# Splitting each row block of a conditioning matrix into four DMA transfers of 4 KiB rows

## The chip, the cores and the metric

The kernel runs on one core of one Trainium2 chip. The metric is the device time of one execution in microseconds (us); three runs give a median. A profile of one further execution is read beside them. Engines are named PE (TensorE), DVE (VectorE), ACT (ScalarE), POOL (GpSimd) and SP (SyncE); the core has 16 DMA engines that all queues share.

## The reference

The kernel computes one layer of a decoder trunk for 256 tokens of width 2048, everything in float32. A conditioning vector `c` of 2048 values gives six modulation vectors, and these scale, shift and gate the two halves of the layer:

```python
cond = jax.nn.silu(c)
mod = (cond @ w_mod[l] + b_mod[l]).reshape(b, N_MOD, 1, D_MODEL)   # w_mod: 2048 x 12288
h = adaln(x, norm1_g[l], mod[:, 0], mod[:, 1])
mix = hybrid_mixer(h, w_in[l], w_out[l], ...)        # four groups of heads, one output projection
x = x + mod[:, 2] * mix
h = adaln(x, norm2_g[l], mod[:, 3], mod[:, 4])
x = x + mod[:, 5] * grouped_moe(h, ...)              # 16 experts, top 2
return rmsnorm(x, final_g)
```

## The kernel before

The program has two stages. The **trunk** (up to about 545 us) computes the modulation, the input projection, the four mixers (convolution A, windowed attention B, state space C, stick-breaking attention D) and the output projection. The **expert stage** (to the end) streams 16 experts of 12 chunks, 2 MB each, through eight buffers of SBUF and multiplies the tokens with them.

All weights of the trunk are items of one list (`stream`). SP issues those that PE reads, in order: `cols` and `first` in the first 150 us, then the halves of the groups of `w_in` (`("g", g, half)`, 1024 rows by 512 columns, so rows of 2048 B) and of `w_out` (`("wo", n4, half)`, also rows of 2048 B), each of 2 MB (a little less for one group) into slot 0 or 1, as soon as PE is done with what was there. From `("wo", 1, 1)` on, SP also issues the first expert chunks (rows of 8192 B) between the halves of `w_out`, by `CHUNKS_BEHIND`.

Columns 0 to 4095 of `w_mod` (shift and scale of the first half) come as `cols`. The other 8192 columns are the 32 items `("mod", r, k)`, with r = 1 or 2 (4096 columns) and k = 0 to 15 (128 rows). They are called row blocks here and numbered 0 to 31. They don't go through PE: in `modulate`, DVE multiplies a block with the 128 values of `cond` that belong to its rows and adds it to an accumulator, 128 x 4096 elements in one instruction (L1321). Blocks use slots 2 and 3 in turn, so there are two in flight at most. POOL issues them in its own queue: for each it waits until DVE has used the block two before it (`mod_used`), then issues the transfer (L504). DVE waits on `mod_full[number % 2]` in `arrived`.

DVE's order of work is written out by hand in `DVE_STEPS`: ("mods", n) means the next n row blocks, and between them stand DVE's parts of the mixers ("D1", "D2", "CV", "C1", "B1", "X" and others), on which PE waits in its own order (`STEPS`). Five blocks come ahead of ("D1", 0), whose result PE reads at L900. Two blocks (22 and 23) come right before ("B1", 1) is finished, which PE reads at L976. PE reads `w_out` at L1063, and the finished accumulators in the steps "M" and "G" (L998 to L1009). ACT loads `x` a second time at L680, 2 MB in rows of 8192 B, by a queue of its own.

The queues in the profile are q1 (SP), q0 (POOL, "software_dynamic") and q10 (ACT).

Of the kernel before, what the change touches and what calls it, by code (L numbers as in the profile page):

```python
# [20 lines left out]
P = 128  # L21
# [7 lines left out]
SLOT = 4096  # L29
# [82 lines left out]
def trunk(nc, x, c, w_mod, b_mod, norm1_g, norm2_g, w_in, w_out, conv_a_w, gn_a, attn_sinks, gn_b,  # L112
# [3 lines left out]
    with ctx:  # L116
# [4 lines left out]
        def at(start, *shape):  # L121
            n = int(np.prod(shape))
            a = mem[:, start:start + n]
            if len(shape) == 2:
                a = a.rearrange("p (a b) -> p a b", b=shape[1])
            elif len(shape) == 3:
                a = a.rearrange("p (a b c) -> p a b c", b=shape[1], c=shape[2])
            return a
# [126 lines left out]
        def ev(name):  # L255
            if name not in sems:
                sems[name] = ctx.enter_context(nc.semaphore(name))
            return sems[name]
# [7 lines left out]
        mod_full = [ev("mod_full0"), ev("mod_full1")]  # L266
# [3 lines left out]
        mod_no = {it: n for n, it in enumerate(mods)}  # L270
# [15 lines left out]
        def last_in(slot, before):  # L286

            return max((n for n in range(before) if slot_of[n] == slot), default=None)

        def transfers(last, slot):  # L290

            return sum(2 if n < NFIRST else 1 for n in range(last + 1) if slot_of[n] == slot and ITEMS[n][0] != "mod")
# [9 lines left out]
        def used(it):  # L302

            if it[0] == "cols":
                return ev("cols_used"), 2 * it[1] + it[2] + 1
            return (mod_used, mod_no[it] + 1) if it[0] == "mod" else (proj_used, pe_no[it] + 1)

        def arrived(eng, it):
            n = where[it]
            if it[0] == "mod":  # L310
                eng.wait_ge(mod_full[mod_no[it] % 2], 16 * (mod_no[it] // 2 + 1))
                return at(slot_of[n] * SLOT, SLOT)
            eng.wait_ge(slot_full[slot_of[n]], 16 * transfers(n, slot_of[n]))
            return at(slot_of[n] * SLOT, SLOT)
# [148 lines left out]
        @block.gpsimd  # L463
        def _(pool):
            nc.gpsimd.memset(ident, 0.0)
            nc.gpsimd.memset(upper, 1.0)
            nc.gpsimd.memset(lower, 1.0)
            nc.gpsimd.memset(strict, 1.0)
            nc.gpsimd.memset(ones, 1.0).then_inc(ev("masks_filled"), 1)
            pool.wait_ge(ev("masks_filled"), 1)  # L470

            def select(m, op, fill, base, step, mult, name):

                nc.gpsimd.affine_select(out=m, in_=m, compare_op=op, fill=fill, base=base,
                                        pattern=[[step, m.shape[1]]], channel_multiplier=mult)\
                  .then_inc(ev(name), 1)

            select(ident, ALU.not_equal, 1.0, 0, -1, 1, "ident_ready")
            select(upper, ALU.is_ge, 0.0, 0, 1, -1, "masks_ready")
            select(lower, ALU.is_ge, 0.0, 0, -1, 1, "masks_ready")  # L480
            select(strict, ALU.is_gt, 0.0, 0, 1, -1, "masks_ready")

            nc.gpsimd.iota(dist, pattern=[[-1, SEQ]], base=P, channel_multiplier=1,
                           allow_small_or_imprecise_dtypes=True).then_inc(ev("dist_filled"), 1)
            pool.wait_ge(ev("dist_filled"), 1)
            select(dist, ALU.is_ge, BIG, P, -1, 1, "dist_cut")
            pool.wait_ge(ev("dist_cut"), 1)
            select(dist, ALU.is_gt, BIG, 0, 1, -1, "masks_ready")
            nc.gpsimd.iota(iota[:, 0:P], pattern=[[1, P]], base=0, channel_multiplier=0,
                           allow_small_or_imprecise_dtypes=True)  # L490
            nc.gpsimd.iota(iota_g[:, 0:P], pattern=[[0, 2], [1, XH]], base=0, channel_multiplier=0,
                           allow_small_or_imprecise_dtypes=True)
            nc.gpsimd.iota(iota_g[:, P:], pattern=[[0, 4], [1, XT]], base=XH, channel_multiplier=0,
                           allow_small_or_imprecise_dtypes=True).then_inc(ev("masks_ready"), 1)

            nc.gpsimd.memset(acc[1], 0.0).then_inc(ev("acc_zeroed1"), 1)
            nc.gpsimd.memset(acc[2], 0.0).then_inc(ev("acc_zeroed2"), 1)

            pool.wait_ge(slot_full[slot_of[NFIRST - 1]], 16 * transfers(NFIRST - 1, slot_of[NFIRST - 1]))
            for it in mods:  # L500
                _, r, k = it
                slot = slot_of[where[it]]
                pool.wait_ge(*used(ITEMS[last_in(slot, where[it])]))
                nc.gpsimd.dma_start(at(slot * SLOT, SLOT), w_mod[0, k * P:(k + 1) * P, r * 4096:(r + 1) * 4096])\  # L504
                  .then_inc(mod_full[mod_no[it] % 2], 16)

            pool.wait_ge(ev("x1_ready"), 4)
            nc.gpsimd.tensor_copy(xacc, x1).then_inc(ev("xacc_ready"), 1)
# [251 lines left out]
        def _(pe):  # L760
# [22 lines left out]
            def first_groups(k):  # L783

                pe.wait_ge(ev("h1_ready"), k + 1)
                w = arrived(pe, ("first", k // 2))[:, 0:2 * FIRSTW].rearrange("p (k n) -> p k n", k=2)[:, k % 2, :]
                wq = w[:, FIRST_B + 8:]
                mm(bank(7)[:, 0:SEQ], w[:, P:2 * P], h1T[:, k, :], start=(k == 0), stop=False,
                   skip_group_check=True)
                mm(bank(6)[:, 0:SEQ], w[:, 0:P], h1T[:, k, :], start=False, stop=False, skip_group_check=True)  # L790
                for t in range(NT):
                    mm(bank(7 - t)[:, SEQ:SEQ + P + 8], h1T[:, k, t * P:(t + 1) * P],
                       w[:, 2 * P:3 * P + 8], start=False, stop=(k == KT - 1), skip_group_check=True)
                for t in range(NT):
                    mm(bank(4 + t), h1T[:, k, t * P:(t + 1) * P], wq[:, 2 * GW:3 * GW],
                       start=(k == 0), stop=(k == KT - 1))
                for m in range(8):

                    if m == 4 and k % 2 == 1 and k < KT - 1:
                        sum_cols(k // 2 + 1)  # L800
                    ins = mm(ps[:, m * SEQ:(m + 1) * SEQ], wq[:, m * P:(m + 1) * P], h1T[:, k, :],  # L801
                             start=(k == 0 and m % 2 == 0), stop=(k == KT - 1 and m % 2 == 1), skip_group_check=True)
                if k % 2 == 1:
                    ins.then_inc(proj_used, 1)
# [19 lines left out]
            def group(g, half):  # L824

                if half == 0:

                    pe.wait_ge(ev("group_out"), {G_XS: 1, G_BC: 2, G_BQ: 5, G_Z: 6, G_AB: 7, G_AC: 8, G_AX: 9}[g])
                w = arrived(pe, ("g", g, half))
                two = bank(pair(g), 2)  # L830
                nt = tiles(g)
                w = w[:, 0:8 * P * nt].rearrange("p (k n) -> p k n", n=P * nt)

                for kk in range(8):
                    for m in range(nt):
                        k = 8 * half + kk
                        ins = mm(two[:, m * SEQ:(m + 1) * SEQ], w[:, kk, m * P:(m + 1) * P], h1T[:, k, :],  # L837
                                 start=(k == 0 and m % 2 == 0), stop=(k == KT - 1 and (m % 2 == 1 or m == nt - 1)),
                                 skip_group_check=True)
                ins.then_inc(proj_used, 1)  # L840
# [451 lines left out]
        def _(dve):  # L1292
# [20 lines left out]
            def modulate(it):  # L1313

                _, r, k = it
                w = arrived(dve, it)
                if k == 0:
                    dve.wait_ge(ev(f"bias_in{r}"), 16)
                else:
                    dve.wait_ge(mod_used, mod_no[it])  # L1320
                V.scalar_tensor_tensor(acc[r], w, cond[:, k:k + 1], acc[r], ALU.mult, ALU.add).then_inc(mod_used, 1)  # L1321
# [519 lines left out]
```

## Time and profile before

| what | us |
|---|---|
| median of 3 runs | 1524.31 |
| lowest, highest | 1521.26, 1526.64 |
| profiled execution, whole time | 1522.19 |
| its span, first to last instruction | 1520.0 |
| PE busy | 1412.7 |
| DVE busy | 567.2 |
| wait of DVE for row blocks (L1321), 10 times | 31.0 |
| wait of PE in the trunk after 140 us, largest two | 4.0 and 2.9 |

The span is the profiled execution's own time less 2.19 us around it. Times of the profile are counted from the first instruction. A granted clock of 1.00 is TensorE's full 2.4 GHz, 0.50 is 1.2 GHz, and a value between them is a mean over a stretch with both.

### The profile page before, as it was taken

The page shows a single profiled execution, that of the slowest core. Times are in us where ns is not written, and L with a number is a line of the kernel's source. Part 1 is how long each engine was busy: PE and PEld are TensorE (multiplying, and loading weights), DVE is VectorE, ACT ScalarE, POOL GpSimd, SP SyncE. Part 2 cuts the span into 40 slices and gives each one's busy share as a digit, 9 for nine tenths or more (in the row PEclk, how much of TensorE's full clock was granted, in tenths as well). Part 3 has the DMA queues.
Part 4 walks back from the last instruction along what each step waited for, and adds up shares of the span by engine and source line. Part 5 has one row for each costly group of instructions (what it writes and reads, how often), then busy time and mean ns, then how long its engine had stood idle before and what let it go on. Part 6 is the DMA issues. An engine that isn't in the chain of part 4 may idle for free.

```text
span 1520.0 us, 15322 instructions
## 1 busy us (share of the span) xinstructions
PE 1412.7 (93%) x6676; PEld 717.0 (47%) x6676; DVE 567.2 (37%) x784; ACT 160.9 (11%) x261; POOL 31.2 (2%) x54
## 2 busy tenths in 40 slices
PE   4989989999999999999989889889999999999995
PEld 3766878888634555335324224224323532532431
DVE  4777488777863034222121122121112212212114
ACT  3000333111100112001001001000000100100102
POOL 2000000000000000000000000000000000000000
PEclk9999999999999999999999999999999999999998
DMA  9999978989799549999999999999999999999993
GB/s 340 370 364 373 359 308 306 377 319 357 290 414 383 205 191 381 422 419 420 420 420 421 420 420 420 421 420 420 421 420 421 402 421 420 420 420 420 420 402 132
DMA packets 120739, 573.66 MB, mean 377 GB/s; under 512 B 6686, under 2 KB 43690, under 8 KB 66730
## 3 DMA queue, kind: packets, MB, share of 16 engines
q1 hardware_dynamic: 113560, 499.28, 81.9%
q0 software_dynamic: 4608, 67.11, 10.9%
q10 hardware_dynamic: 2452, 5.43, 1.0%
q8 instruction: 105, 1.72, 0.5%
q14 instruction: 14, 0.11, 0.0%
HBM read 569.71 MB, written 2.10 MB: 376 GB/s over the span
## 4 chain that ended last, share of the span: by engine, by line
PE 63%; DMA 27%; DVE 7%; issue 1%; ACT 1%; SPq 1%; ACTq 0%; DVEq 0%; POOLq 0%
PE ps L1150 19%; DMA mem<-in_moe_w_up 12%; PE ps L1181 11%; PE ps L837 8%; DMA mem<-in_moe_w_gate 7%; PE ps L1063 6%; DMA mem<-in_w_mod 6%; PE ps L1098 6%; DVE mem L1355 3%; PE ps L1118 2%; PE ps L1159 2%; DMA mem<-in_w_out 2%; DVE mem L1321 1%; DVE mem L1303 1%; PE ps L1185 1%
## 5 line engine op out<-in xcount | busy, mean ns | idle before, releaser
L1150 PE MATMUL ps<-mem 128*64 128x512 f32 x2048 | 455.4, 595 | 32.9 <-DMA mem<-in_moe_w_up 22.8
L1150 PEld LDWEIGHTS ps<-mem 128*64 128x64 f32 x2048 | 141.2, 137 | 334.7 <-issue 334.5
L1303 DVE TENSOR_TENSOR mem<-mem,ps 128x1024 f32<-128x1024 f32 (+1 forms) x100 | 100.9, 1038 | 418.1 <-ACT mem L721 250.9
L1181 PE MATMUL ps<-mem 128*64 128x512 f32 x1024 | 230.2, 597 | 11.3 <-ACT mem L724 6.6
L837 PE MATMUL ps<-mem 128*128 128x256 f32 x864 | 189.6, 380 | 1.1 <-ACT mem L555 1.1
L837 PEld LDWEIGHTS ps<-mem 128*128 128x128 f32 x864 | 163.3, 190 | 24.9 <-ACT mem L555 1.5
L1303 DVE TENSOR_TENSOR mem<-ps,mem 128x512 f32<-128x512 f32 (+4 forms) x103 | 58.1, 603 | 297.5 <-PE ps L1181 129.9
L1321 DVE SCALAR_TENSOR_TENSOR mem<-mem 128x4096 f32<-128x4096 f32 x32 | 143.4, 4482 | 31.8 <-DMA mem<-in_w_mod 31.0
L1181 PEld LDWEIGHTS ps<-mem 128*64 128x64 f32 x1024 | 69.3, 137 | 150.0 <-issue 149.8
L1063 PE MATMUL ps<-mem 128*128 128x512 f32 x256 | 113.4, 601 | 2.9 <-DMA mem<-in_w_out 2.9
L1355 DVE SCALAR_TENSOR_TENSOR mem<-mem 128x512 f32<-128x512 f32 x120 | 90.2, 752 | 4.8 <-DVE mem L1355 0.5
L721 ACT ACTIVATE mem<-ps 128x512 f32<-128x512 f32 x16 | 9.6, 597 | 749.3 <-PE ps L1150 643.5
L1098 PE MATMUL ps<-mem 128*128 128x192 f32 (+1 forms) x512 | 86.8, 325 | 0.0
L1098 PEld LDWEIGHTS ps<-mem 128*128 128x128 f32 x512 | 80.3, 196 | 13.5 <-issue 13.0
L1063 PEld LDWEIGHTS ps<-mem 128*128 128x128 f32 x256 | 48.7, 192 | 63.1 <-issue 63.0
L1303 DVE TENSOR_TENSOR mem<-mem 128x384 f32<-128x384 f32 (+9 forms) x123 | 61.9, 532 | 8.1 <-ACT mem L604 3.1
L1118 PE MATMUL ps<-mem 64*128 64x512 f32 x256 | 63.3, 614 | 0.8 <-DVE mem L1303 0.8
L801 PE MATMUL ps<-mem 128*128 128x256 f32 x256 | 62.3, 394 | 0.0
L801 PEld LDWEIGHTS ps<-mem 128*128 128x128 f32 x256 | 49.4, 195 | 13.5 <-issue 7.7
L1658 DVE COPY mem<-ps 128x512 f32<-128x512 f32 x16 | 11.1, 691 | 102.8 <-PE ps L1107 102.8
L1118 PEld LDWEIGHTS ps<-mem 64*128 64x128 f32 x256 | 22.1, 186 | 41.7 <-issue 39.7
L706 ACT ACTIVATE mem<-ps,mem 128x192 f32<-128x192 f32 (+1 forms) x64 | 26.8, 499 | 67.0 <-PE ps L1098 67.0
(262 smaller groups left out, 677.9 us busy)
## 6 DMA issues: line engine op xcount, KB each, us to landing
mem<-in_moe_w_gate SPq DMA_DIRECT2D x64, 2048.0 KB, 28.3
mem<-in_moe_w_up SPq DMA_DIRECT2D x64, 2048.0 KB, 27.3
mem<-in_moe_w_down SPq DMA_DIRECT2D x64, 2048.0 KB, 27.7
mem<-in_w_mod POOLq DMA_DIRECT2D x32, 2048.0 KB, 10.8
mem<-in_w_mod SPq DMA_DIRECT2D x32, 1024.0 KB, 12.6
mem<-in_w_in SPq DMA_DIRECT2D x12, 2048.0 KB, 15.1
mem<-in_w_out SPq DMA_DIRECT2D x8, 2048.0 KB, 11.5
mem<-in_w_in SPq DMA_DIRECT2D x8, 1544.0 KB, 10.3
```

Source lines behind the costliest of these rows:

```text
L706: ins = nc.scalar.activation(o, x, ACT.Identity, scale=a2[:, kt:kt + 1], bias=sh2[:, kt:kt + 1])
L801: ins = mm(ps[:, m * SEQ:(m + 1) * SEQ], wq[:, m * P:(m + 1) * P], h1T[:, k, :], start=(k == 0 and m % 2 == 0), stop=(k == KT - 1 and m % ...
L837: ins = mm(two[:, m * SEQ:(m + 1) * SEQ], w[:, kk, m * P:(m + 1) * P], h1T[:, k, :], start=(k == 0 and m % 2 == 0), stop=(k == KT - 1 and ...
L1063: ins = mm(bank(2 * (n % 2) + t), yT[:, kt, t * P:(t + 1) * P], w[:, kk, :], start=(half == 0 and kk == 0), stop=(half == 1 and kk == 7))
L1098: ins = mm(o[:, c], x1[:, t, feature(kt)], pos1h[:, t, c], start=(t == 0), stop=(t == NT - 1))
L1118: ins = mm(bank(b + 2 * h + t), pgT[e % 2][rows, t, :], y_sb[rows, 512 * p:512 * p + 512], start=True, stop=not full)
L1150: ins = mm(bank(own(e) + m)[XH * hf:XH * hf + XH, :], xg[e % 2][:, kt, 0:XH], ws[m][:, kk, hf * 512:(hf + 1) * 512], start=(kt == 0), stop ...
L1159: ins = mm(bank(own(e) + 2)[XT * c4:XT * c4 + XT, :], xg[e % 2][:, kt, XH:CAP], ws[c4 // 2][:, kk, (c4 % 2) * 512:(c4 % 2 + 1) * 512], sta ...
L1181: ins = mm(bank(own(e) + 1 + q)[XH * h:XH * h + XH, :], hidT[:, f, 0:XH], w[:, f % 2, c0:c0 + 512], start=(f == 0), stop=(f == 7))
L1303: return V.tensor_tensor(o, a, b, op)
L1321: V.scalar_tensor_tensor(acc[r], w, cond[:, k:k + 1], acc[r], ALU.mult, ALU.add).then_inc(mod_used, 1)
L1355: ins = V.scalar_tensor_tensor(a, w[:, r, :], cond[:, k:k + 1], a, ALU.mult, ALU.add)
```

## The change

Each row block is loaded by four transfers, one after another in the same queue, each of 128 rows by 1024 columns. A row of a transfer is then 4096 B in place of 16384 B. The four add 64 to the semaphore in place of 16, and DVE waits for all four. The bytes, buffers, order and all other instructions stay as they are.

```diff
             if it[0] == "mod":
-                eng.wait_ge(mod_full[mod_no[it] % 2], 16 * (mod_no[it] // 2 + 1))
+                eng.wait_ge(mod_full[mod_no[it] % 2], 64 * (mod_no[it] // 2 + 1))
                 return at(slot_of[n] * SLOT, SLOT)
...
                 pool.wait_ge(*used(ITEMS[last_in(slot, where[it])]))
-                nc.gpsimd.dma_start(at(slot * SLOT, SLOT), w_mod[0, k * P:(k + 1) * P, r * 4096:(r + 1) * 4096])\
-                  .then_inc(mod_full[mod_no[it] % 2], 16)
+                for q in range(4):
+                    c0 = r * 4096 + q * 1024
+                    nc.gpsimd.dma_start(at(slot * SLOT + q * 1024, 1024), w_mod[0, k * P:(k + 1) * P, c0:c0 + 1024])\
+                      .then_inc(mod_full[mod_no[it] % 2], 16)
```

## Rows read from the trace of the kernel before

**Rows 1.** The page: span, the queue of POOL, shares of the chain.
```profile
span 1520.0 us, 15322 instructions
...
q0 software_dynamic: 4608, 67.11, 10.9%
...
PE 63%; DMA 27%; DVE 7%; issue 1%; ACT 1%; SPq 1%; ACTq 0%; DVEq 0%; POOLq 0%
```

**Rows 2.** Windows in the expert stage: stretch, its length, then busy time by engine.
```profile
770.00:1000.00 230.00, 205.06 (x964) 79.73 (x966) 46.95 (x73) 13.99 (x28) 0.00 (x0) 1.00 1.01 420
```

**Rows 3.** Waits of PE, 140 to 545 us: total, times, longest.
```profile
PE ps L900 <- DVE mem L1303: 4.0, 1, 4.0
PE ps L1063 <- DMA mem<-in_w_out: 2.9, 1, 2.9
PE ps L779 <- DVE mem L1355: 2.7, 1, 2.7
...
PE ps L976 <- DVE mem L1303: 1.2, 1, 1.2
```

**Rows 4.** Timeline, first row blocks: start, us, what, idle time before it.
```profile
150.12 1.21 POOL L504 DMA_DIRECT2D mem<-in_w_mod  x2 [138.40 <-PE ps L801]
...
161.01 4.49 DVE L1321 SCALAR_TENSOR_TENSOR mem<-mem 128x4096 f32<-128x4096 f32 x1 [12.12 <-DMA mem<-in_w_mod]
...
189.68 4.48 DVE L1321 SCALAR_TENSOR_TENSOR mem<-mem 128x4096 f32<-128x4096 f32 x1 [2.47 <-DMA mem<-in_w_mod]
...
197.22 2.08 PE L900 MATMUL ps<-mem 128*128 128x512 f32 x2 [4.02 <-DVE mem L1303]
```

**Rows 5.** Landing times: one uncontended row block (256 us), one w_out half (409 us).
```profile
DMA to landing us min/median/max: 7.7/7.7/7.7
...
DMA to landing us min/median/max: 25.9/25.9/25.9
```

**Rows 6.** The DMA view, 428 to 432 us, q0 beside q1: packets, MB, share.
```profile
GB/s 287 901 737 512 348 492 0 61 737 655 512 410 655 0 61 737 553 512 594 492 0 61 737 553 696 410 492 0 61 737 553 696 410 492 0 82 717 553 717 389
...
q0 software_dynamic: 93, 1.52, 89.8%
q1 hardware_dynamic: 88, 0.18, 11.7%
```

**Rows 7.** The DMA view, 422 to 426 us: q10 beside q1.
```profile
q10 hardware_dynamic: 162, 1.33, 80.1%
q1 hardware_dynamic: 162, 0.33, 21.8%
```

**Rows 8.** The DMA view, 368 to 374 us: q0 nearly alone.
```profile
DMA packets 196, 2.57 MB, mean 428 GB/s; under 512 B 27, under 2 KB 27, under 8 KB 41
...
q0 software_dynamic: 171, 2.54, 99.4%
```

**Rows 9.** Windows of the trunk; the last three columns are clock, DMA share, GB/s.
```profile
197.00:203.00 6.00, 5.78 (x13) 3.35 (x14) 5.04 (x3) 0.00 (x0) 0.53 (x1) 0.72 1.05 431
...
435.00:450.00 15.00, 14.91 (x31) 6.59 (x32) 7.19 (x4) 0.00 (x0) 1.06 (x2) 0.89 1.03 417
...
144.00:150.00 6.00, 3.40 (x20) 3.11 (x21) 3.50 (x8) 0.00 (x0) 0.00 (x0) 1.00 1.05 386
```

**Rows 10.** The DMA view, 182 to 189 us: block 4 beside a w_in half.
```profile
q0 software_dynamic: 142, 2.10, 70.7%
q1 hardware_dynamic: 406, 0.83, 30.8%
```

**Rows 11.** Timeline, later row blocks and the PE work around them.
```profile
377.22 4.49 DVE L1321 SCALAR_TENSOR_TENSOR mem<-mem 128x4096 f32<-128x4096 f32 x1 [0.43 <-DMA mem<-in_w_mod]
...
435.09 15.67 PE L1063 MATMUL ps<-mem 128*128 128x512 f32 x32 [2.89 <-DMA mem<-in_w_out]
...
468.99 4.49 DVE L1321 SCALAR_TENSOR_TENSOR mem<-mem 128x4096 f32<-128x4096 f32 x1 [1.30 <-DMA mem<-in_w_mod]
...
481.28 1.08 PE L998 MATMUL ps<-mem 128*64 128x512 f32 x4
```

## The prediction

> **What bounds the kernel now.** I read the page first: the chain that ended last is mostly PE, with DMA behind it [rows 1]. The windows then say where each of the two rules. In the expert stage the DMA engines are full at 420 GB/s and PE is idle a tenth of the time [rows 2]; a stream of fixed bytes runs there, its buffers come free as PE starts on the experts, and so a microsecond lost or won by PE in the trunk moves the whole stage, and the end, by about a microsecond. The row blocks are all in the trunk. There PE sets the pace: its waits after 140 us are few, and the list of them is the place to look [rows 3]. Two of them hang on the transfers that the change touches. The 4.0 us at L900 is DVE being late with ("D1", 0) because five row blocks stand ahead of it, each waited for. The 2.9 us at L1063 is a half of w_out being late; it took 25.9 us from issue to landing, where a row block without company takes 7.7 us for as many bytes [rows 5]. A third, 1.2 us at L976, comes after blocks 22 and 23. DVE's 31.0 us of waits for row blocks are otherwise hidden: PE doesn't wait behind them.
>
> **What shares the DMA engines.** Why is w_out so slow? Between 428 and 432 us the POOL queue (packets of 16384 B) and SP's queue (2048 B) were served 93 and 88 packets: one for one, so the bytes went 8 to 1, 1.52 MB against 0.18 MB [rows 6]. The GB/s slices (0.1 us each) repeat about every 0.7 us, which is one large and one small packet of one engine (below: 0.61 + 0.085 us). ACT's queue with 8192 B against SP's shows the same, 162 and 162 packets [rows 7]. So the queue with larger packets takes the larger share. The Trainium skill (DMA: Bandwidth & Descriptors, Queues, rings and completion order) says that an engine round-robins between queues and drains a whole packet of some 9 to 17 descriptors from one before it switches; the round-robin is what the trace shows, the turn of many descriptors isn't, at the 0.7 us period of these rows. What that rule would make of the change is a rival below.
>
> **The change, step by step.**
>
> 1. *Shares.* With 4096 B packets, q0 against q1's 2048 B goes 2 to 1 in place of 8 to 1: q1 gets a third, some 137 GB/s in place of 47. Against 8192 B (expert chunks, x) q0 falls from two thirds to one third. Alone it keeps everything.
>
> 2. *Rate of the smaller packets.* 2048 B packets ran at 386 GB/s (144 to 150 us, [rows 9]), 8192 B at 420 [rows 2], 16384 B at 428 [rows 8]. Over 16 engines that is 85, 312 and 612 ns a packet; between the first two, 4096 B comes to 161 ns, an estimate, or 408 GB/s. A block of 2.10 MB then takes 5.1 us in place of 4.9: +0.2 us each.
>
> 3. *Issuing.* 96 more instructions on POOL. Two cost 1.21 us now [rows 4], so four are 2.1 to 2.4 us a block. POOL has nothing else to do between blocks, and a quarter of a block needs 1.25 us on the DMA engines, twice its issue, so the first quarter moves while the others are issued and the queue isn't dry: 0 is taken. Bounds: 0, and the whole 1.6 us by which the fourth is issued later. The fixed part of a transfer, 7.7 − 4.9 = 2.8 us, overlaps in a queue: from 161.01 to 189.68 DVE received four blocks, 7.2 us each [rows 4], less than the 7.7 that one needs alone, though some had company. I take 0 for the extra three; the bound is 2.8 us each in series (rival 1).
>
> 4. *Before L900.* The chain is block 0 landing (10.9 us after issue [rows 4]), DVE, block 2 landing, DVE, block 4 landing, DVE, D1, PE. Two buffers make it so: block 2 is issued when DVE has used block 0. Each of the three is 0.2 us longer by item 2. Block 4 has company: while its 2.10 MB moved, a w_in half moved 0.83 MB [rows 10]; at 2 to 1 it can take 1.05 MB, so 0.22 MB more ahead of block 4, 0.5 us at 419 GB/s. Blocks 0 and 2 have almost none. Sum 3 × 0.2 + 0.5 = 1.1, say **+1.2 us** with the start of block 4 waiting for block 3's tail. No cover: PE already waits here. Bounds +0.5 (shares alone) and, with the 1.6 us of item 3 on three blocks, +6.
>
> 5. *Before L976.* Block 23 landed 0.4 us after DVE had finished with 22 [rows 11]. The two come back to back with little company (q0 has 99% of the queue bytes [rows 8]), so 23 lands 2 × 0.2 us later, and PE waits 1.6 us in place of 1.2: **+0.4 us** (bounds 0.2 and 2).
>
> 6. *The rest of the blocks.* In the other places DVE waits for PE or for ACT soon after the block, or the block has been there for microseconds; a block beside a w_in half lands 1 to 2 us later and is hidden so. Late in the trunk the blocks fall behind the expert chunks: the last one, read by DVE at 468.99, can come 3 us later (a third of the bandwidth for its first half, not two thirds), done at 476.5; PE needs it at 481.28 [rows 11]. Cost 0; if it were over 7.8 us late, PE would wait.
>
> 7. *At L1063.* The half of w_out competes from about 413 us with the tail of block 26, blocks 27 and 28, and the second load of x, each 2.10 MB. Now it ends last, its final byte at about 433.5, 1.4 us ahead of its landing. With a third beside row blocks it gets some 0.7 MB in the five microseconds until x starts (before 0.25), then, 4 : 2 : 8 with row block and x, 0.06 MB a us as before, and a third again afterwards. I get its last byte at 431.8, with 1.0 MB of block 28 still to come: 1.7 us earlier, so PE waits 1.2 us in place of 2.9. A second gain hangs on it: after that wait the granted clock was 0.89 over 15 us, so at the lower level for a part of it, 15 × 0.11 = 1.7 us lost [rows 9], seen in the 15.67 us of the 32 matmuls [rows 11]. After the shorter wait of 2.7 us at L779 the window stays at 1.00 [rows 3, 9], so I take it that after 1.2 us the clock doesn't fall. Sum **−1.7 − 1.7 = −3.4 us**. Bounds: 0, and −2.9 − 1.7 = −4.6 us. The clock’s fall after L900 (0.72 from 197 us, [rows 9]) stays, as that wait gets longer.
>
> Sum: +1.2 + 0.4 − 3.4 = −1.8 us. The profiled execution, 1520.0 + 2.2 around it = 1522.2 us, becomes 1520.4; it stands 2.1 us below the median of the runs, and by that median the forecast is 1524.3 − 1.8 = **1522.5 us**.
>
> **Rivals.**
>
> *1. Slower: small transfers aren't hidden.* If each quarter keeps a part of its fixed 2.8 us to itself (issue, completion), every block lands later. L900 pays three times and L976 twice: 5 us for each us per block. With the gain at L1063 lost too, this passes +0.3% (4.6 us) from about 0.6 us per block on (5 × 0.6 + 1.6), or 1.3 us with the gain kept. With half a us for each of the three extra quarters it is +7.5 + 1.6 = 1533 us. For it: nothing in the trace of before shows four software transfers in a row. Against: blocks 0 and 1, item 3. The Trainium skill (DMA: Bandwidth & Descriptors, Anatomy of one DMA) gives each transfer from GpSimd some 2.0 us and its bytes at 436 GB/s, and advises 1 MiB or more; in series this would be 4 × 3.2 = 12.8 us in place of 6.8, an estimate, +6 us a block.
>
> *2. The turn is a whole group of descriptors.* If a quarter's packets of one engine go in one turn (8 × 4096 B against 2048 B), q0 keeps or raises its share, w_out isn't helped, and what is left is 5 × 0.2: +1.0 us, 1525.3. Against: one for one in [rows 6, 7]. The skill's rule named above would go this way.
>
> *3. The wait at L1063 vanishes whole*, its clock loss too, and L900 pays only item 2's part: −4.6 + 0.6 + 0.4 = −3.6 us, 1520.7; with nothing lost elsewhere −4.6, the edge of 0.3%.
>
> *4. The clock falls all the same* or w_out gains less than a microsecond: about +0.5 us, 1524.8.
>
> **How the numbers follow.** Forecast 0.45, rival 4 0.18, rival 2 0.10, rival 3 0.09, rival 1 0.18. The forecast, 2 and 4 and the milder half of 1 lie within 0.3%, which is about what a measurement of this kernel can tell from no change; rival 3 comes near its edge and may fall beyond it with the spread of runs (1521.3 to 1526.6), and is counted as faster. So faster 0.09, same 0.75, slower 0.16. The range runs from rival 3 with the spread, 1517.5, to a mild rival 1, 1530.
>
> **What the profile would show.** Right: q0 with 18432 packets; beside q1, equal counts of packets and bytes 2 to 1; the w_out half issued near 410 landing in 24 us or so; the wait at L1063 near 1.2 us and a clock of 1.00 after it; L900's wait near 5.2 us; the uncontended block at 7.9 us. Wrong: an uncontended block at 8.5 us or more (rival 1), bytes of q0 and q1 still 8 to 1 (rival 2), a clock of 0.89 after 435 us (rival 4), or a new wait of PE, at L998 above all.

## The result and the profile after

The change made the kernel slower by 0.37%: 1530.03 us (10 runs, 1524.19 to 1532.85) against 1524.47 us (10 runs, 1519.91 to 1527.34), ratio 1.0037 with an interval of 1.0023 to 1.0051. In time that is +5.6 us (3.5 to 7.8). The forecast was 1522.5. Of the three cases of the forecast (faster or slower by over 0.3%, or the same within it), "slower" came true, though the interval reaches inside 0.3%.

The profiled execution took 1532.22 us. Its page, beside [rows 1] (from line 504 on, a line of before stands two lines further down in the changed kernel):

```profile
span 1530.4 us, 15418 instructions
...
q0 software_dynamic: 18432, 67.12, 11.4%
...
L1323 DVE SCALAR_TENSOR_TENSOR mem<-mem 128x4096 f32<-128x4096 f32 x32 | 143.4, 4482 | 59.2 <-DMA mem<-in_w_mod 58.6
...
L506 POOL DMA_DIRECT2D mem<-in_w_mod x128 | 67.3, 533 | 389.4 <-DVE mem L1323 241.4
```

Four times the packets, as the change says. DVE's waits for row blocks went from 31.0 to 58.6 us. Whether that costs anything is read from PE's waits over the same stretch as [rows 3]:

```profile
PE ps L902 <- DVE mem L1305: 7.2, 1, 7.2
PE ps L1011 <- DVE mem L1323: 4.3, 1, 4.3
PE ps L936 <- DVE mem L1487: 2.5, 1, 2.5
PE ps L978 <- DVE mem L1305: 1.6, 1, 1.6
```

The wait of 2.9 us for w_out has gone whole; no wait for a DMA is left in the list. In its place stands one of 4.3 us at L1011 that before did not have. L902 had 4.0 us before, L978 1.2. L936 had 1.3, in a line of the same list of before that matters below:

```profile
PE ps L934 <- DVE mem L1485: 1.3, 1, 1.3
```

The half of w_out for which PE had waited (issued at 409 us before, at 418 us after) landed after 22.7 us instead of 25.9. A row block that has the DMA engines nearly to itself (issued at 261.8 us) landed 7.9 us after its first quarter was issued, as forecast, against 7.7 before.

The shares of the DMA engines, from the DMA view of 185 to 190 us (GB/s in slices of 0.125 us; then queue, packets, MB, share):

```profile
GB/s 393 410 393 475 311 508 377 442 344 475 344 459 377 410 377 442 344 475 311 475 344 410 410 410 393 459 360 475 344 475 311 492 328 459 328 459 311 410 393 459
...
q0 software_dynamic: 359, 1.29, 65.2%
q1 hardware_dynamic: 359, 0.74, 38.5%
```

One for one in packets, and so 2 to 1 in bytes: what the forecast said of shares holds. Equal counts alone would also come from equal turns of many packets, but the slices go up and down about every 0.25 us, which fits one packet of each queue in turn on one engine (0.16 + 0.085 us by item 2 of the forecast), as the 0.7 us of [rows 6] did. So the rule of the Trainium skill that the forecast was weighed against (DMA: Bandwidth & Descriptors, Queues, rings and completion order) isn't what this pair of queues shows.

**Where the time went.** I cut the trunk at the first matmul of a group of lines and took the starts from PE's timeline; a stage is the distance of two starts. L889, L934, L967 and L976 each run twice, and their second group is taken. Two more profiles, one of each kernel unchanged (before_again, 1528.01 us; after_again, 1528.99 us), show what repeats. Lines are those of before; us.

| stage | before | before_again | after | after_again |
|---|---|---|---|---|
| L837 to L889 (holds the wait at L900) | 55.06 | 57.03 | 58.79 | 55.17 |
| L889 to L934 | 77.27 | 77.26 | 78.40 | 78.59 |
| L934 to L967 | 81.07 | 81.08 | 82.61 | 82.58 |
| L967 to L976 | 16.77 | 16.69 | 17.24 | 17.01 |
| L976 to L989 | 34.76 | 34.76 | 34.76 | 34.76 |
| L989 to L1009, first | 22.16 | 20.29 | 17.38 | 17.43 |
| L1009, first to second | 29.60 | 33.41 | 33.97 | 34.10 |
| L1009, second, to L1087 | 68.20 | 68.20 | 70.38 | 70.39 |
| L1087 to the end | 971.51 | 971.36 | 971.34 | 970.88 |

Mean of the right pair less mean of the left: +0.9, +1.2, +1.5, +0.4, 0, −3.8, +2.5, +2.2 and −0.3, in sum +4.6 us, beside +5.6 by the medians. The first stage varies by up to 3.6 us within one kernel, so its +0.9 is not a finding; ahead of it the starts of the profiles differ by up to 3 us too. Ahead of L989, the others repeat within 0.3 us in each kernel. The two stages from L989 to the second L1009 repeat in the changed kernel, but not in the kernel before, where they add up to 51.76 and to 53.70 us (after: 51.35 and 51.53); their sum counts, −1.3 us by the means. The experts take the same time in all, so what the trunk loses comes through to the end whole.

Three groups of rows tell what the stages hold. PE's timeline (start, us, what, idle time before it), at the second and at the new wait:

```profile
302.72 2.90 PE L936 MATMUL ps<-mem 128*128 128x512 f32 x3 [2.45 <-DVE mem L1487]
...
488.68 1.93 PE L1011 MATMUL ps<-mem 128*32 128x512 f32 x8 [4.30 <-DVE mem L1323]
```

Windows behind these two waits, and between them behind the wait that has gone (third last column: the granted clock), with the same stretches of before under them (the one behind 435 us stands in [rows 9]):

```profile
296.00:330.00 34.00, 31.55 (x173) 25.88 (x172) 23.46 (x22) 4.80 (x5) 7.22 (x15) 0.95 0.76 285
...
435.00:450.00 15.00, 14.39 (x38) 6.80 (x38) 7.82 (x6) 2.35 (x2) 3.67 (x7) 1.00 1.04 404
...
485.00:500.00 15.00, 11.32 (x40) 5.19 (x41) 4.22 (x3) 3.44 (x7) 0.00 (x0) 0.77 1.03 407
```

```profile
296.00:330.00 34.00, 34.00 (x180) 29.10 (x181) 23.15 (x18) 3.41 (x4) 1.58 (x3) 1.00 0.85 331
...
485.00:500.00 15.00, 15.00 (x42) 6.58 (x41) 3.04 (x5) 0.94 (x4) 0.00 (x0) 1.00 0.89 353
```

So the clock is 1.00 behind 435 us (it was 0.89, [rows 9]), and below it, at the lower of its two levels for a part of the window, behind 296 and 485 us, where before has 1.00. Last, POOL's and DVE's timelines around the late blocks:

```profile
431.09 0.53 POOL L506 DMA_DIRECT2D mem<-in_w_mod  x1 [8.81 <-DVE mem L1323]
440.22 1.58 POOL L506 DMA_DIRECT2D mem<-in_w_mod  x3 [8.60 <-issue]
445.41 2.09 POOL L506 DMA_DIRECT2D mem<-in_w_mod  x4 [3.61 <-DVE mem L1323]
459.37 2.09 POOL L506 DMA_DIRECT2D mem<-in_w_mod  x4 [11.86 <-DVE mem L1323]
```

```profile
454.59 4.48 DVE L1323 SCALAR_TENSOR_TENSOR mem<-mem 128x4096 f32<-128x4096 f32 x1 [9.47 <-DMA mem<-in_w_mod]
...
475.57 4.49 DVE L1323 SCALAR_TENSOR_TENSOR mem<-mem 128x4096 f32<-128x4096 f32 x1 [9.45 <-DMA mem<-in_w_mod]
484.14 4.49 DVE L1323 SCALAR_TENSOR_TENSOR mem<-mem 128x4096 f32<-128x4096 f32 x1 [0.88 <-DMA mem<-in_w_mod]
```

POOL issues one quarter of block 28 and then nothing for 8.60 us, though it waits for no semaphore ("issue": the profile shows nothing that held it). Elsewhere the four of a block take 2.1 us, and the pauses within them are at most 0.5. This is not the small cost of more instructions that the forecast priced; it is one stop at one place. Block 28 is late by it, and with two buffers the blocks behind it are too.

### The profile page after: what moved, and what is told of

The parts are those of the page before. It is cut to its first block, busy times and chain, and to the rows that moved or that the text cites. A ratio compares the mean times of both kernels' runs of the same rounds, so it can differ in the third digit from the quotient of the medians.

```text
span 1530.4 us, 15418 instructions
## 1 busy us (share of the span) xinstructions
PE 1420.8 (93%) x6676; PEld 721.0 (47%) x6676; DVE 567.0 (37%) x784; ACT 161.1 (11%) x261; POOL 81.5 (5%) x150
## 4 chain that ended last, share of the span: by engine, by line
PE 57%; DMA 28%; DVE 9%; issue 3%; SPq 1%; ACT 1%; POOL 1%; ACTq 0%; DVEq 0%; POOLq 0%
PE ps L1152 19%; DMA mem<-in_moe_w_up 12%; PE ps L1183 11%; DMA mem<-in_w_mod 9%; DMA mem<-in_moe_w_gate 6%; PE ps L1100 6%; PE ps L839 5%; PE ps L1065 4%; DVE mem L1323 4%; DVE mem L1357 3%; PE ps L1120 2%; PE ps L1161 2%; DVE mem L1305 1%; PE ps L803 1%; PE ps L1187 1%
## 5 line engine op out<-in xcount | busy, mean ns | idle before, releaser
L839 PE MATMUL ps<-mem 128*128 128x256 f32 x864 | 189.6, 380 | 1.1 <-ACT mem L557 1.1
L1323 DVE SCALAR_TENSOR_TENSOR mem<-mem 128x4096 f32<-128x4096 f32 x32 | 143.4, 4482 | 59.2 <-DMA mem<-in_w_mod 58.6
L506 POOL DMA_DIRECT2D mem<-in_w_mod x128 | 67.3, 533 | 389.4 <-DVE mem L1323 241.4
L803 PE MATMUL ps<-mem 128*128 128x256 f32 x256 | 65.4, 408 | 0.0
```

What stands on the lines that cost most here:

```text
L506: nc.gpsimd.dma_start(at(slot * SLOT + q * 1024, 1024), w_mod[0, k * P:(k + 1) * P, c0:c0 + 1024])\
```

## The experiments

**One part of the blocks alone.** In these kernels only some of the 32 blocks go in quarters; the others go as before.

```
+        def split(m):
+            return m < 6             # split_0_5; others: 26 <= m <= 28, m >= 24,
+                                     # 12 <= m <= 14, m >= 6, m < 26
+        def mod_target(m):
+            return sum(64 if split(j) else 16 for j in range(m % 2, m + 1, 2))
...
-                for q in range(4):
-                    c0 = r * 4096 + q * 1024
+                n_parts = 4 if split(mod_no[it]) else 1
+                for q in range(n_parts):
+                    width = SLOT // n_parts
+                    c0 = r * 4096 + q * width
```

*split_0_5*, the six blocks ahead of L900:

> Only row blocks 0 to 5 come in four transfers of 1024 columns, all later ones whole as before. Theory (packets of 4096 B lose their place beside the other queues, each place pays for itself): the wait of PE before the D1 result (L900 before) is 7 us in place of 4.0, block 3 takes about 15 us to land in place of 11.7, the wait for w_out stays at 2.9 us with its clock loss, POOL shows no hole of 8 us; time about 1527.5, +3 us. Rival, my forecast: +1.2 us there. Rival that only the late part of the kernel costs: 1524.5, no change.

*split_26_28*, the three that compete with w_out:

> Only row blocks 26, 27 and 28, those beside the late half of w_out, come in four transfers. Theory: the wait for w_out is 0 in place of 2.9 us, the granted clock stays at 1.00 after it, nothing is lost at D1; POOL has no hole of 8 us between the quarters of block 28 (fewer than 113 transfers were issued before); the last row block is at most 2 us late, hidden. Time about 1520, -4.6 us. Rival (the hole in POOL's issue comes from the crowded DMA queues at this place and not from the number of transfers): hole of about 8 us again, a new wait of about 4 us at the step M2, time about 1525.

*split_12_14*, the three ahead of L934:

> Only row blocks 12, 13 and 14 in four transfers. Theory: the block 14 comes 1 to 2 us late for the C2 step, PE waits about 2.5 us there in place of 1.3, so the stretch up to C2 is 78.4 in place of 77.3 us, and the granted clock falls behind it (82.6 in place of 81.1 us up to B1); everything else as before. Rival: this loss needs the earlier blocks to be late too, and the stretches stay at 77.3 and 81.1.

*split_24_31*, all late ones:

> Row blocks 0 to 23 whole, 24 to 31 in four transfers. Theory: all stretches before M0 as in the kernel before (77.3, 81.1, 16.7 us), no hole, the w_out half at 435 us in time; from M0 to M2 48 to 50 us if nothing else of w_out is late, time about 1521. Rival, from the kernel with only 26 to 28 split (54.1 us there, with 4.7 us for the w_out half after next): what w_out gains at 435 us it loses at 470 us, since the expert chunks ahead of it in its own queue take their turn too; M0 to M2 about 52 to 54, time 1524 to 1526.

*split_6_31*, all but the first six:

> Row blocks 0 to 5 whole, 6 to 31 in four transfers: 110 transfers in all, so block 28 is reached after 94 of them and the whole kernel stays below the 113 at which the changed kernel stopped. Theory (the 8.7 us hole comes from the count): no hole within block 28, the last row block is read about 8 us earlier, no wait at M2 and no clock loss behind it; the stretch from M0 to M2 is 48 to 50 us in place of 51.5 and from M2 to the experts 68.2 in place of 70.4; D1 to C2 still loses 1.2 and C2 to B1 1.5 us. Time about 1524.5. Rival (place, not count): hole and M2 wait as in the changed kernel, 1529.

*split_0_25*, all but the last six:

> Row blocks 0 to 25 in four transfers, 26 to 31 whole. Theory (the 8.7 us hole in POOL's issue within block 28 makes the last block late, and that alone makes PE wait at M2): no hole, M2 has no wait, M2 to the experts is 68.2 us in place of 70.4; the w_out half at 435 us is late again as in the kernel before, M0 to M2 52 us; the losses before M0 (1.2 and 1.5 us at C2) stay. Time about 1528. Rival: the last block is late anyway and M2 waits; 1530.

Measured (time and ratio to the kernel before on the same chip; the stages as above, each in us; "stop" is the pause in POOL's issue):

| kernel | us | ratio, interval | L837 to L889 | L889 to L934 | L934 to L967 | L989 to L1009 | L1009 to L1009 | to L1087 | stop |
|---|---|---|---|---|---|---|---|---|---|
| split_0_5 | 1525.35 | 1.0006, 0.9991 to 1.0022 | 56.24 | 77.27 | 81.07 | 22.44 | 29.60 | 68.20 | none |
| split_26_28 | 1524.57 | 1.0006, 0.9993 to 1.0020 | 55.23 | 77.26 | 81.08 | 18.17 | 35.95 | 68.21 | none |
| split_12_14 | 1525.49 | one run | 54.11 | 78.31 | 82.77 | 23.69 | 29.60 | 68.20 | none |
| split_24_31 | 1524.70 | 1.0008, 0.9994 to 1.0023 | 54.78 | 77.27 | 81.08 | 18.46 | 35.81 | 68.20 | none |
| split_6_31 | 1526.01 | 1.0016, 1.0003 to 1.0029 | 49.16 | 79.33 | 82.76 | 18.82 | 35.24 | 68.20 | none |
| split_0_25 | 1526.88 | 1.0029, 1.0014 to 1.0044 | 50.13 | 78.10 | 82.74 | 21.95 | 29.60 | 68.22 | none |
| all 32 (after) | 1530.03 | 1.0037, 1.0023 to 1.0051 | 58.79 | 78.40 | 82.61 | 17.38 | 33.97 | 70.38 | 8.6 |

What follows. (1) The first six blocks in quarters cost nothing that can be measured (interval −0.1 to +0.2%), and their stage lies within what the unchanged kernel shows. That stage says little in any case: split_6_31 does the same in it as the kernel before and took 49.16 us, not 55 or 57.

(2) The loss ahead of L934 comes exactly where blocks 12 to 14 are quartered, in split_12_14 with nothing else changed. In the six profiles of this document that have them whole the stage took 77.26 or 77.27 us, in the thirteen that have them in packets of 4096 B 78.10 to 79.33 (without four_16k, below). DVE's timeline, the kernel before and then split_12_14, whose L1331 is L1321 of before, and PE's wait there, whose L944 is L934 of before:

```profile
271.75 4.48 DVE L1321 SCALAR_TENSOR_TENSOR mem<-mem 128x4096 f32<-128x4096 f32 x1 [0.34 <-DMA mem<-in_w_mod]
```

```profile
274.76 4.48 DVE L1331 SCALAR_TENSOR_TENSOR mem<-mem 128x4096 f32<-128x4096 f32 x1 [3.65 <-DMA mem<-in_w_mod]
...
291.02 4.48 DVE L1331 SCALAR_TENSOR_TENSOR mem<-mem 128x4096 f32<-128x4096 f32 x1 [1.12 <-DMA mem<-in_w_mod]
...
PE ps L944 <- DVE mem L1495: 2.4, 1, 2.4
```

Block 12, beside a w_in half, is used 14.3 us after its issue in place of 11.0. Block 14 waits for block 12's buffer, so it is issued 3 us later, and DVE, which before had it without a wait, now waits 1.12 us. PE waits 2.4 us where it waited 1.3. The stage behind it took 82.5 us or more in ten of the thirteen profiles, as in the changed kernel, whose window there showed the lower clock, and 81.07 or 81.08, as before, in three (small_early, wide_20 and x_later_quartered, below): this 1.5 us usually comes, but not always.

(3) Where blocks 26 to 28 are quartered, the wait for w_out at 435 us shrinks (L989 to L1009 17.4 to 18.8 us in this table, against 20.3 to 23.7 in the five profiles that have them whole and x in its place), and the gain is lost in the next stage. PE's timeline of split_26_28, whose L1073 is L1063 of before:

```profile
435.45 13.97 PE L1073 MATMUL ps<-mem 128*128 128x512 f32 x32 [0.59 <-DMA mem<-in_w_out]
469.88 15.50 PE L1073 MATMUL ps<-mem 128*128 128x512 f32 x32 [4.70 <-DMA mem<-in_w_out]
```

The 32 matmuls behind 435 us take 13.97 us in place of 15.67, but the w_out half that is needed 34 us later, in time in one profile of the kernel before and 1.98 us late in the other, now is 4.70 us late, and slow matmuls stand there. From L989 to the second L1009 it is 54.12 us, against 51.76 and 53.70 for the kernel before.

(4) The stop in POOL's issue decides where the late blocks cost and, as far as the stages tell, not how much. From L989 to L1087 the five profiles with blocks 26 to 31 whole took 119.8 to 121.9 us (mean 120.7). With the late blocks quartered and no stop it is 122.33 (split_26_28), 122.47 (split_24_31) and 122.26 us (split_6_31), lost at w_out, and 121.33 in split_6_31_wide_20 below. With the stop it is 121.73 and 121.92 us (after, after_again), lost at L1011 and behind it. So the stop explains the new wait, but these stages don't show that the kernel would be faster without it. (split_6_31, without it, has the lower ratio, 1.0016 against 1.0037, but the intervals overlap and its first stage was short.)

(5) split_0_25 has neither the stop nor the wait behind it and is still slower, 0.14 to 0.44%. In its stages only point 2 (0.8 and 1.7 us) and 0.2 us ahead of L976 show a loss. The intervals of split_0_25 and of the whole change overlap, so what the late blocks cost is shown by the stages, not by the times.

**Fewer transfers, or larger packets.** Both send a block in another cut (the new lines in words):

```
-                for q in range(4):
-                    ... at(slot * SLOT + q * 1024, 1024) <- columns q*1024 to q*1024+1023
+                for h in range(2):       # two_4k: rows of 4096 B still, two transfers
+                    ... dst[:, h] <- src[:, h], both "p (b a n) -> p a b n", a=2, n=1024
+                for q in range(4):       # four_16k: rows of 16384 B, four transfers
+                    ... mem[q*32:(q+1)*32, slot] <- w_mod rows q*32 to q*32+31 of the block
```

> All row blocks in two transfers in place of four, but with packets of 4096 B as well (each transfer takes every other group of 1024 columns). Theory (packet size counts, not the number of transfers): at D1, at the C2 result and at w_out the waits are those of the changed kernel (7.2, 2.5, 0). The hole in POOL's issue depends on how many packets its queue has been given: 9 for each engine and quarter, 113 quarters gave 1017, and the 114th made the hole; with 17 for each of these transfers the hole would come at the 61st (60 x 17 = 1020), the first of block 30, and not within block 28. Time 1526 to 1529. Rival (each transfer costs by itself): the wait at D1 goes back half way, to about 5.5 us, time about 1527 or less. Rival on the hole (place, not count): hole within block 28 again.

> All row blocks in four transfers, but by rows: 32 rows of 4096 columns each, so packets of 16384 B as before and 128 transfers as in the changed kernel. Theory (packet size): the waits of before, 4.0 at D1 and 2.9 at w_out with its clock loss, no hole in the issue (3 packets an engine and transfer, 384 in all); time 1524.5, within 2 us. Rival (number of transfers, issue and completion): slower, wait at D1 of 6 us or more, 1528 or more.

*two_4k*: 1530.23 us, ratio 1.0039 (1.0023 to 1.0054). Half the transfers of the change, the same packets, the same loss. So the loss goes with the packet size, not with the number of instructions. Its wait for w_out did not vanish (L989 to L1009 20.12 us). Its q0 row has 17408 packets, 17 for each transfer and engine (17408 / 64 / 16), where the change has 9. The stop is there too, at another place. POOL's timeline:

```profile
444.05 1.43 POOL L507 DMA_DIRECT2D mem<-in_w_mod  x2 [12.90 <-DVE mem L1323]
451.81 1.43 POOL L507 DMA_DIRECT2D mem<-in_w_mod  x2 [6.33 <-issue]
464.28 1.42 POOL L507 DMA_DIRECT2D mem<-in_w_mod  x2 [11.04 <-DVE mem L1323]
```

The buffer of block 30 was free at 450.1 us and its first transfer, POOL's 61st, was issued 1.7 us after that, while block 29 was still moving (16 packets of q0 in the next half microsecond). PE doesn't wait at the second L1009 for the last block but, as in split_26_28, for w_out (two waits, 5.3 us in all).

*four_16k*: 1680.80 us, ratio 1.1041 (1.0996 to 1.1085). It doesn't tell what it was made for. A transfer of 32 rows into 32 partitions is slow by itself: from 152 to 172 us, with the row blocks in flight, the DMA engines moved 228 GB/s, DVE gets block 3 15.2 us after its issue though the packets are of 16384 B, and everything behind the blocks suffers, PE's waits above all:

```profile
PE ps L840 <- DMA mem<-in_w_in: 89.1, 8, 28.6
PE ps L1066 <- DMA mem<-in_w_out: 44.3, 1, 44.3
PE ps L903 <- DVE mem L1306: 25.4, 1, 25.4
```

**Is the stop tied to the count of transfers?** POOL's 113th transfer precedes it. These kernels issue more of them ahead of it: twenty of 8 B a row, twenty of 800 B a row, or the first quarter of block 0 two or eight times more. POOL waits for each of them to land (tiny_20: for all twenty at once).

```
+            for i in range(20):          # tiny_20: 2 columns; wide_20: 200 columns
+                nc.gpsimd.dma_start(at(XG + 5656, 200), w_mod[0, 0:P, 200 * i:200 * i + 200]).then_inc(ev("wide_in"), 16)
+                pool.wait_ge(ev("wide_in"), 16 * (i + 1))
...
+                if it == mods[0]:        # dup_2, dup_8
+                    for i in range(2):
+                        nc.gpsimd.dma_start(at(slot * SLOT, 1024), w_mod[0, 0:P, 4096:5120]).then_inc(ev("dup_in"), 16)
+                        pool.wait_ge(ev("dup_in"), 16 * (i + 1))
```

> The changed kernel with 20 more transfers in POOL's queue, each 128 rows of 8 bytes to an unused place, issued and waited for in POOL's idle time before the first row block (9 packets an engine and transfer, like a quarter of a block). Theory (POOL stops to issue when the count of its packets passes about 1020 on each engine, and goes on when its queue has run empty): the hole comes 20 quarters earlier, between the first and the second quarter of block 23, and is gone from block 28. Rival (the hole belongs to the crowded queues at 431 us): it stays within block 28.

> The changed kernel with 20 more transfers of 128 rows by 800 bytes in POOL's queue before the first row block, each waited for: 144 packets each, as many as a quarter of a block (the 20 of 8 bytes a row had only 32 each, and moved only a pause of 0.5 us to block 23). Theory (count of packets an engine, 9 each, limit near 1020): the hole that lasts until the queue is empty comes after the first quarter of block 23 and block 28 has none. Rival (count of transfers or place): a pause of 0.5 us at block 23 and the long hole within block 28 as in all runs with every block quartered.

> The kernel with blocks 6 to 31 quartered, which had no hole, with 20 more transfers of 800-byte rows ahead, so that block 28 comes after 114 transfers in place of 94. Theory (the hole needs more than 113 transfers before it, whatever they are): the hole of some 8 us is back within block 28. Rival (it needs blocks 0 to 5 quartered, or only row blocks count): no hole.

> The changed kernel with the first quarter of row block 0 loaded two more times ahead of it, each waited for. Theory (the stop comes with the 114th transfer of this shape, 9 descriptors an engine each, 1026 in all, and lasts until POOL's queue is empty): it comes two quarters earlier, after the third quarter of block 27, and block 28 has none. Rival (place): it stays after the first quarter of block 28.

> The same with eight more loads; block 0 comes some 35 us later, and PE waits for it at D1. Theory: the stop comes eight quarters earlier, after the first quarter of block 26, when the queue is nearly empty, so it is short (2 to 5 us), and block 28 has none. Rival: it stays after the first quarter of block 28.

One run each: tiny_20 1526.64, wide_20 1533.99, split_6_31_wide_20 1530.45, dup_2 1538.62, dup_8 1568.17 us (the last two start block 0 late by their own waits). In all but split_6_31_wide_20 the stop comes at the same transfer, the second quarter of block 28, with 8.88, 8.61, 8.90 and 8.51 us. POOL's timeline of dup_8, with eight transfers more ahead of it:

```profile
466.49 0.53 POOL L510 DMA_DIRECT2D mem<-in_w_mod  x1 [8.81 <-DVE mem L1327]
475.52 1.57 POOL L510 DMA_DIRECT2D mem<-in_w_mod  x3 [8.51 <-issue]
```

split_6_31_wide_20 (110 transfers of row blocks, and twenty others) has none. So neither the number of all transfers nor the instructions run decide it, nor the place, as split_6_31 quarters block 28 too and has no stop. The stop appears in every kernel that had 113 quarter transfers out that POOL never waited for, and in none with 110 or fewer. By packets of an engine: 113 × 9 = 1017 ahead of the stop and 1026 with the next; in two_4k 60 × 17 = 1020 and 1037 with the next; 110 × 9 = 990 where there is none. Both kinds of stop lie around 1024.

The Trainium skill says that GpSimd writes descriptors of 16 B (DMA: Bandwidth & Descriptors, Terms) to rings in a reserved part of SBUF (the same page, SWDGE vs HWDGE vs iDMA) of 16 KiB per partition (Debugging Trainium Hangs, Descriptor Overflow). If an engine's ring fills one partition of it, that makes 1024 descriptors, an estimate from these pages. A full ring would then explain the place. It leaves the length open: in the changed kernel POOL's queue had run nearly empty when the issue went on at 440.22 us (9 packets of q0 from 439.5 to 440 us), in two_4k it had not. No run took that apart: an experiment with extra transfers that POOL doesn't wait for, or with one wait of POOL put in near block 20, wasn't made. I leave it as a guess.

**Taking away what competes.** *small_early* moves ScalarE's six small loads ahead of the wait behind which they stood, so that they don't run beside blocks 3 and 4:

```
+            act.dma_start(...)  x6       # from behind the wait to ahead of it
             act.wait_ge(proj_used, KT // 2)
```

> The changed kernel with ACT's six small loads (router weights and five vectors, packets of 32 to 128 bytes) issued before ACT waits for the first projection, so some 15 to 100 us earlier, not beside row block 3. Theory (a row block in packets of 4096 B loses a turn to each small packet, and block 3 is late for that): block 3 lands in 12 us or less in place of 15.3, the wait at D1 shrinks by 2 us or more, time about 1528. Rival (the w_in half and the four transfers make it late): block 3 still needs 14 us or more, time 1530.

1527.96 us, ratio 1.0025 (1.0011 to 1.0038). Block 3 came at most 8.8 us after its issue instead of 15.3, block 4 then took 12.3, and PE's wait at L902 was 4.5 us where the change has 7.2. The stage is 55.59 us, no better than before, and the stop (9.05) and the wait at L1011 (4.2) stay. The interval doesn't set it apart from the whole change.

*x_later* holds the second load of x back until PE has finished with the half of w_out ahead of the late one, in the kernel before (whole) and after (quartered), to take a competitor from w_out and the blocks (one line put in ahead of the load):

```
+                    act.wait_ge(proj_used, pe_no[("wo", 1, 0)] + 1)
                     act.dma_start(xtok, x[0].rearrange("(t p) d -> p t d", p=P)).then_inc(ev("x_in"), 16)
```

> The kernel before, with ACT's second load of x held back until PE has finished with the half of w_out before (some 10 us later), so it no longer runs beside the w_out half that is late at 435 us. Theory (w_out lost its bandwidth to row blocks and x together, 82 GB/s beside x): the half lands some 4 us earlier, the wait of 2.9 us and its clock loss go, time about 1520, -4 us, if x itself isn't late for DVE at 444 us. Rival: what is moved collides with the next half of w_out, which is then late at 466 us; time 1523 to 1525.

> The changed kernel with the same delay of the x load. It tells whether the hole within block 28 belongs to the crowd of three queues: theory (POOL waits there until its own queue is empty, which x makes slow): hole still there, but 3 to 5 us long, as the queue empties faster. Rival (the hole is set off by the x load): no hole.

*x_later_whole*: 1526.95 us, ratio 1.0015 (0.9999 to 1.0031); *x_later_quartered*: 1525.88 us, one run. The second in PE's timeline:

```profile
469.15 15.75 PE L1066 MATMUL ps<-mem 128*128 128x512 f32 x32 [6.49 <-DMA mem<-in_w_out]
```

With the blocks whole or quartered, the first wait for w_out vanishes (L989 to L1009 17.38 and 17.37 us) and the next grows, 5.0 and 6.5 us; the two stages together are 54.26 and 55.37 us, no better than the 51.76 and 53.70 of before. This is point 3 again with a quite different edit. Neither is a version that beats the kernel before, and none of the others is. In x_later_quartered POOL's stop is 3.62 us, at the same transfer: there x doesn't compete and the queue had less left to move.

## Why the prediction was wrong

The forecast was −1.8 us for +5.6. The step that failed is item 6, "The rest of the blocks … Cost 0": blocks 12 to 14 cost 2.7 us. With it failed item 7, a gain of 3.4 us that is silent on what it would meet: from L989 to L1087, where the gain at L1063 and the late blocks meet, the change loses 0.9 us by the means of two profiles.

- *Item 1 (shares) and item 2 (rate)* held: 359 packets against 359; 404 GB/s over the five microseconds of that view, where packets of 2048 B are among them (estimate for 4096 B alone: 408); 7.9 us for the block without company.
- *Item 3 (issuing)* took 0 for more instructions, and two_4k, with half of them, has the same time. Its other half, "the queue isn't dry", is wrong at one place: the stop of 8.60 us, for which nothing in the trace of before spoke. None of the rivals had it; rival 1 priced a loss on each block, and that isn't there (7.9 us for the block without company, where its sign was 8.5 or more; split_0_5: 1.0006).
- *Item 4 (+1.2 us ahead of L900)* is not shown. The wait was 7.2 us, two more than forecast, but the stage is 58.79 and 55.17 us against 55.06 and 57.03 of before. What isn't lost behind the blocks there is often lost at a w_in half instead. PE's waits in before_again:

```profile
PE ps L837 <- DMA mem<-in_w_in: 4.9, 1, 4.9
PE ps L1063 <- DMA mem<-in_w_out: 4.7, 2, 2.7
...
PE ps L934 <- DVE mem L1485: 1.3, 1, 1.3
```

  The profile on which item 4 stood had the wait at L900 of 4.0 us and none for w_in; this one of the same kernel has it the other way round. One profile was too little for a chain of three blocks with company.
- *Item 5 (+0.4 us ahead of L976)*: as forecast, 1.2 to 1.6 us, the stage +0.4, though one profile with these blocks whole (split_26_28) has a wait of 1.7 there too.
- *Item 6, the block beside a w_in half.* "1 to 2 us later and hidden so" was small for the size (block 12 came 2.3 us later in the changed kernel, 3.3 in split_12_14, and handed it on to block 14 by the shared buffer) and wrong for the cover: DVE's result behind block 14 is what PE waits for at L934, and the row that says so, a wait of 1.3 us in the lists of before and of before_again, has no part in the item. Price: 1.2 us, and 1.5 us more behind it by the clock, which I hadn't put down. split_12_14 has both alone.
- *Item 6, the last block.* From L989 on, it was read after 40.46 us before (468.99 − 428.53). Quartered but without the stop it is read after 43.8 us (split_24_31): 3.3 later, the forecast's 3. With the stop it is 46.81 (484.14 − 437.33). The cover was a microsecond less than the forecast's 7.8, as PE reads the result at the second L1009, ahead of L998: 51.76 us after L989, less 44.95 when DVE was done, is 6.8 us. And PE now gets there 4.7 us earlier, because of item 7's own gain. 6.8 − 6.35 − 4.7 = −4.3, the wait at L1011. The cover was reckoned against PE's old schedule, and the forecast had moved that schedule one item further down. Behind the wait the stage is 2.2 us longer, at the lower clock for a part of it.
- *Item 7 (−3.4 us)* was too careful for its place: the wait vanished and the clock stayed at 1.00, 4.8 us in all against the first profile of before (3.8 by the means), as rival 3 had it. But the DMA engines are full there (407 GB/s over 431 to 452 us), and what w_out gets earlier, something else gets later: the next-but-one half of w_out (split_26_28: 4.70 us late) or the last block. From L989 to the second L1009 the change keeps 1.3 us of it by the means, where the two profiles of before differ by 1.9.

Sum of what repeats: +1.2 + 1.5 + 0.4 − 1.3 + 2.2 = +4.0 us, within the measured 3.5 to 7.8. It is 5.8 us from the forecast's −1.8: 2.7 by item 6 ahead of L967, 4.3 by item 7 together with the last block (+0.9 for −3.4), less the 1.2 of item 4 that is not shown. The 0.9 us ahead of L889 and what lies ahead of it can't be told from the spread. Of the rivals none was right: the price of rival 1 came, its mechanism didn't.

## What to carry to other kernels

Where the DMA engines are full, as here at 407 GB/s, smaller packets on one queue hand bandwidth to another and make none; ask what will be late next, and reckon each cover against PE's schedule as the other items leave it, not as it was. A list of waits must be read to its end before a late transfer is called hidden: here the 1.3 us at L934 was the warning. And take stages from two profiles of the unchanged kernel before trusting a wait of a few microseconds in one.

## What the runs showed of the hardware

- POOL stopped issuing for 8.5 to 9.1 us in seven profiles of kernels with all 32 blocks in quarters, always ahead of the 114th quarter transfer of the row blocks, for 3.62 us at the same place in x_later_quartered, and for 1.7 us ahead of the 61st of two_4k's, without a semaphore to wait for. Why stays open, as told above.
- The length of a wait alone doesn't decide whether PE's clock falls behind it. In before_again 32 matmuls took 13.97 us behind a wait of 2.72 us and 15.67 us behind one of 1.98:

```profile
438.93 13.97 PE L1063 MATMUL ps<-mem 128*128 128x512 f32 x32 [2.72 <-DMA mem<-in_w_out]
470.64 15.67 PE L1063 MATMUL ps<-mem 128*128 128x512 f32 x32 [1.98 <-DMA mem<-in_w_out]
```

  Likewise L934 to L967 took 82.6 us in after and 82.77 in split_12_14, behind waits of 2.5 and 2.4 us, but 81.07 in wide_20 and in small_early, behind 2.7 and 2.3.
- Splitting a block by rows, 32 partitions a transfer, made the kernel 10.4% slower with the same bytes and the same packet size; the DMA engines moved 228 GB/s over the first twenty microseconds of it.
- Two queues that compete were served nearly equal numbers of packets here, whatever their sizes: 93 against 88 at 16384 and 2048 B [rows 6], 359 against 359 at 4096 and 2048 B, 144 against 142 at 4096 and 8192 B (448 to 452 us).
